# Retention values projected with tokens as rows, their mean taken off by ScalarE, and half a gate slot moved ahead of head 0's products

## The chip, the cores and the metric

One core of a Trainium2 chip runs the whole kernel. The metric is the device time in microseconds, the median of several executions; three of the kernel before took 2006.74 to 2007.55 us.

## What is computed

The kernel is a block of several stages for 512 tokens of width 1024, all in float32: attention with a compressed, a selected and a window branch ("nsa") beside a retention branch, their merge, two feed-forward parts, a second mixer and a cross-attention. The change is in the retention branch:

```
q_r, k_r: 4 heads of 128 (with rotary)      v_r: 4 heads of 256
o   = retention(q_r, k_r, v_r)              causal, scores times a decay; linear in v_r
mu  = mean(o, axis=-1); var = mean((o - mu) ** 2)
o   = (o - mu) * rsqrt(var + GN_EPS)        per token and head, over its 256 features
y_b = (o * silu(z_r)) @ w_ret_o
```

As o is linear in the values, the kernel takes the mean over the 256 features off the values, and o comes out with mean 0.

## The kernel before, in words

Activations lie with the features in the partitions and the 512 tokens in the free dimension. All weights come as one stream of slots of 128 x 1024 numbers (0.5 MB) through a ring of six raw slots, loaded by the DMA queue of SyncE, which waits for the semaphore `s_used` (slots used up). ScalarE makes the high part of a slot (`split_hi`, L578, tile w_hi, a ring of four), VectorE the low part (`split_lo`, L1078, w_lo), and TensorE multiplies three products for each of the 8 blocks of 128 rows: w_hi by act_hi, w_hi by act_lo, w_lo by act_hi (`gemm`, L1802, 24 matmuls of 512 columns). The results go in turn to two banks, ACC, and `s_acc` counts tiles that have been emptied. Slots are split three ahead of their use (AHEAD).

The stretch that matters runs from some 100 us to 360 us. First come 16 **attention units**: four head pairs p, with four blocks of 128 queries i each. A unit with i has i + 1 blocks of keys. Per unit TensorE turns the scaled probabilities (L1891, L1997), does the first one to three k blocks of one slot of the stage `ret_in` (the lead), then the scores of the next unit (L1964 to L1972), the products with the values (L2009 to L2014), and the rest of the slot. VectorE masks and finds maxima (L1348 to L1366), makes the sums and scales the probabilities (L1374 to L1384), and rotates a retention query or key (L1330 to L1337) where there is one. ScalarE does the exps (L762 to L769), takes the turned probabilities out of the banks (L774 to L779), empties a ret_in tile (`ret_in_leaves`, L755) and splits a slot. The four slots of a pair p are query, key and the two value tiles of retention head p.

Then comes **retention**, four heads h. Its order on TensorE, written out by hand: two times four transposes that turn the values of a head to tokens in the partitions (`ret_turn_values`, L1891 with ret_v), four score matmuls (L2032), eight products of values and decayed scores (L2039), the turn of the next head's values, gate slot 2h of the stage `z_ret` (24 matmuls), the variance (L2047), gate slot 2h + 1. VectorE: `centre_values` (L1399 to L1403: sums over the turned values, minus the mean, written to ret_v_tokens), the decay of the scores (L1417), splits, `gate_leaves` (L1409), the reciprocal of the root (L1424) and the scaling of the outputs. ScalarE: squares and copies of the outputs (L798, L800), splits, the root (L803). POOL only loads the decay table for each head, head 0's once the attention is out.

Of the kernel before, what the change touches and what calls it, by code (L numbers as in the profile page):

```python
# [11 lines left out]
ALU = mybir.AluOpType  # L12
# [187 lines left out]
def block_program(nc, xT, mem_t, w_all, params, consts, rope, decay, w_gate, w_dt, w1k, w1v, w2k, w2v, out_t):  # L200
    ctx = ExitStack()
    with ctx:
# [91 lines left out]
        RVT = place("ret_v_tokens", [P, SC, RET_DV], 52)  # L294
        RDEC = place("ret_decay", [P, S], 72)
        RMV = place("ret_v_sums", [P, 2, SC], 112)
        RMS = place("ret_v_sum", [P, SC], 112.25)
# [118 lines left out]
        def ret_v_bank(e):  # L416

            return (0, 2)[e]
# [149 lines left out]
        def _(act):  # L568
# [176 lines left out]
            def ret_in_leaves(p, s):  # L745


                act.wait_ge(s_used, SLOT0["ret_in"] + p * 4 + s + 1)
# [316 lines left out]
        def _(dve):  # L1065
# [284 lines left out]
            for p in range(NSA_PAIRS):  # L1350
                for i in range(SC):
# [15 lines left out]
                    if u:  # L1367
                        split_lo(SLOT0["ret_in"] + u - 1 + AHEAD)
# [21 lines left out]
            split_lo(SLOT0["ret_in"] + NSA_PAIRS * SC - 1 + AHEAD)  # L1390
# [3 lines left out]

            def centre_values(h):

                for e in range(2):
                    dve.wait_ge(sem("ret_v_turned"), h * 2 + e + 1)
                    ins = V.reduce_sum(RMV[:, e, :], PS[ret_v_bank(e)][:].rearrange("p (c f) -> p c f", c=SC), AX)  # L1399
                chain.link(ins)  # L1400
                chain.link(TT(RMS[:], RMV[:, 0, :], RMV[:, 1, :], ALU.add))
                for e in range(2):
                    STT(out=RVT[:, :, e * P:(e + 1) * P], in0=RMS[:].unsqueeze(2).broadcast_to([P, SC, P]),  # L1403
                        scalar=-1.0 / RET_DV, in1=PS[ret_v_bank(e)][:].rearrange("p (c f) -> p c f", c=SC), op0=ALU.mult,
                        op1=ALU.add).then_inc(sem("ret_v_tokens"), 1)
# [5 lines left out]
            centre_values(0)  # L1411
            for h in range(RET_HEADS):
# [6 lines left out]
                if h + 1 < RET_HEADS:  # L1419
                    centre_values(h + 1)  # L1420
# [348 lines left out]
        def _(pe):  # L1769
# [212 lines left out]

            nsa_scores(0)
            for p in range(NSA_PAIRS):
                for i in range(SC):
# [13 lines left out]
                    gemm("ret_in", u, HH, HL, ks=range(0, lead))  # L1999
# [20 lines left out]
            def ret_turn_values(h):  # L2020
                for e in range(2):
                    turn(ret_v_bank(e), RV[:, h * 2 + e, :], SC).then_inc(sem("ret_v_turned"), 1)
# [477 lines left out]
```

## Time and profile before

| what | value |
| --- | --- |
| median of 3 runs | 2007.41 us |
| the profiled execution | 2005.59 us, its span 2003.4 us |
| TensorE matmuls | 1958.6 us busy, 98% of the span |
| VectorE | 1128.3 us, 56% |
| ScalarE | 850.7 us, 42% |
| mean granted clock of TensorE | 0.995 |
| chain that ended last | TensorE 91%, VectorE 5%, ScalarE 2% |

TensorE is busy almost all the time, in every stage. The shares are averages over stages with other limits; what a change in the retention is worth has to be read from its own stretch, in the timeline, where each row is one instruction or a run of equal ones with its start and its duration, and in brackets the idle time ahead of it and what ended it.

### The profile page before, as it was taken

Reading aid. Unit: us, or ns where it says so; the run is one execution under the profiler, and the core shown is the slowest. Engines: PE = TensorE matmul, PEld = TensorE weight load, DVE = VectorE, ACT = ScalarE, POOL = GpSimd, SP = SyncE. Lnnn points to the kernel's source line nnn. Section 1 sums busy time; section 2 is a strip of 40 time slices with the busy share of each in tenths; the row PEclk is TensorE's granted clock in tenths of the full one; section 3 lists DMA queues with packets and bytes.
Section 4 is the critical chain, followed back from the end, with each engine's and each line's share of the span. In section 5 each row is a group of like instructions: output and inputs, shape, how many; then the busy total and the mean of one; then the engine's idle time right before and its main releaser. Section 6 shows DMA issues by size and latency. Waiting matters only on the chain.

```text
span 2003.4 us, 25728 instructions
## 1 busy us (share of the span) xinstructions
PE 1958.6 (98%) x10336; PEld 1591.7 (79%) x10336; DVE 1128.3 (56%) x1853; ACT 850.7 (42%) x1486; POOL 81.8 (4%) x99
## 2 busy tenths in 40 slices
PE   8999999999999999999999999999999999999997
PEld 6767777788888888888877777888898788888886
DVE  5567765644455444422637888885655465444323
ACT  4155532533444222222427777784435453222221
POOL 0000000000010000000200000011100020000000
PEclk9999999999999999999999999999999999999998
DMA  7111111223323222232221111113233222222231
GB/s 282 54 33 53 54 63 53 85 89 105 98 67 106 95 95 95 89 95 91 86 84 64 64 64 54 53 43 105 74 117 115 85 74 95 95 95 92 87 97 61
DMA packets 49430, 170.53 MB, mean 85 GB/s; under 512 B 5520, under 2 KB 8080, under 8 KB 48928
## 3 DMA queue, kind: packets, MB, share of 16 engines
q1 hardware_dynamic: 48816, 166.73, 25.5%
q0 software_dynamic: 496, 2.16, 0.3%
q8 instruction: 82, 1.34, 0.3%
q14 instruction: 36, 0.29, 0.0%
HBM read 166.77 MB, written 2.10 MB: 84 GB/s over the span
## 4 chain that ended last, share of the span: by engine, by line
PE 91%; DVE 5%; ACT 2%; issue 1%; DMA 0%; SPq 0%; DVEq 0%
PE acc L1802 58%; PE bank L1802 18%; PE bank L1891 2%; PE bank L2103 1%; PE acc L2303 1%; PE bank L1964 1%; PE bank L2138 1%; PE bank L2039 1%; DVE bank L1158 1%; PE bank L1937 1%; DVE w_lo L1078 1%; PE bank L2290 1%; PE bank L2324 1%; DVE residual L1164 1%; PE bank L1824 1%
## 5 line engine op out<-in xcount | busy, mean ns | idle before, releaser
L1078 DVE TENSOR_TENSOR w_lo<-w_raw,w_hi 128x1024 fp32r<-128x1024 f32 (+2 forms) x306 | 365.9, 1198 | 305.1 <-ACT w_hi L578 304.7
L1802 PE MATMUL acc<-act_hi,w_hi 128*128 128x512 f32 (+1 forms) x1160 | 457.9, 395 | 17.4 <-DVE w_lo L1078 9.6
L1802 PE MATMUL acc<-act_lo,w_hi 128*128 128x512 f32 (+1 forms) x1160 | 444.8, 383 | 0.0
L1802 PE MATMUL acc<-act_hi,w_lo 128*128 128x512 f32 (+1 forms) x1160 | 444.8, 383 | 0.0
L578 ACT ACTIVATE w_hi<-w_raw 128x1024 fp32r<-128x1024 f32 (+2 forms) x306 | 314.4, 1029 | 211.4 <-PE acc L1802 180.9
L1802 PEld LDWEIGHTS acc<-act_hi,w_hi 128*128 128x128 f32 x1160 | 218.5, 188 | 72.2 <-issue 17.4
L1802 PEld LDWEIGHTS acc<-act_hi,w_lo 128*128 128x128 f32 x1160 | 218.5, 188 | 46.9
L1802 PEld LDWEIGHTS acc<-act_lo,w_hi 128*128 128x128 f32 x1160 | 218.8, 189 | 45.4 <-issue 2.2
L1802 PE MATMUL bank<-act_hi,w_hi 128*128 128x512 f32 (+1 forms) x520 | 192.7, 370 | 1.2 <-DVE w_lo L1078 1.2
L1802 PE MATMUL bank<-act_lo,w_hi 128*128 128x512 f32 (+1 forms) x520 | 191.0, 367 | 0.0
L1802 PE MATMUL bank<-act_hi,w_lo 128*128 128x512 f32 (+1 forms) x520 | 190.9, 367 | 0.0
L1802 PE MATMUL acc<-ffn_lo,w_hi 128*128 128x512 f32 (+1 forms) x352 | 134.2, 381 | 0.0
L1802 PE MATMUL acc<-ffn_hi,w_lo 128*128 128x512 f32 (+1 forms) x352 | 134.2, 381 | 0.0
L1802 PE MATMUL acc<-ffn_hi,w_hi 128*128 128x512 f32 (+1 forms) x352 | 134.2, 381 | 0.0
L1802 PEld LDWEIGHTS bank<-act_hi,w_hi 128*128 128x128 f32 x520 | 97.8, 188 | 19.4 <-DVE w_lo L1078 1.4
L1802 PEld LDWEIGHTS bank<-act_lo,w_hi 128*128 128x128 f32 x520 | 97.8, 188 | 18.0 <-issue 0.2
L1802 PEld LDWEIGHTS bank<-act_hi,w_lo 128*128 128x128 f32 x520 | 97.8, 188 | 17.8
L602 ACT ACTIVATE ffn_hi<-product 128x512 fp32r<-128x512 f32 x44 | 27.8, 632 | 195.7 <-DVE product L1485 195.7
L1124 DVE TENSOR_TENSOR square_sum<-square_sum,evacuated 128x512 f32<-128x512 f32 (+1 forms) x47 | 31.1, 662 | 99.8 <-ACT evacuated L619 99.7
L838 ACT ACTIVATE evacuated<-evacuated 128x512 f32<-128x512 f32 x44 | 27.8, 632 | 121.4 <-DVE evacuated L1479 121.4
L1802 PEld LDWEIGHTS acc<-ffn_hi,w_lo 128*128 128x128 f32 x352 | 66.2, 188 | 14.2
L1802 PEld LDWEIGHTS acc<-ffn_lo,w_hi 128*128 128x128 f32 x352 | 66.1, 188 | 14.0
(452 smaller groups left out, 3012.3 us busy)
## 6 DMA issues: line engine op xcount, KB each, us to landing
w_raw<-w_all SPq DMA_DIRECT2D x282, 512.0 KB, 3.3
w_raw<-w_all SPq DMA_DIRECT2D x16, 384.0 KB, 3.1
residual<-xT SPq DMA_DIRECT2D x8, 256.0 KB, 7.7
cmp_w_k<-w1k SPq DMA_DIRECT2D x1, 2048.0 KB, 8.0
cmp_w_v<-w1v SPq DMA_DIRECT2D x1, 2048.0 KB, 12.2
w_raw<-w_all SPq DMA_DIRECT2D x8, 256.0 KB, 2.6
out_t<-residual SPq DMA_DIRECT2D x16, 128.0 KB, 1.7
ret_decay<-decay POOLq DMA_DIRECT2D x4, 256.0 KB, 3.2
```

The source lines that it names most:

```text
L578: A(WH[:, c % HI_RING, 0:nb * P], WR[:, c % RAW_RING, 0:nb * P], ACT.Copy).then_inc(s_hi, 1)
L602: A(dst, PR[:, j % 2, 0:n], ACT.Copy).then_inc(s_ph, 1)
L838: A(ev(up, t), ev(up, t), ACT.Silu).then_inc(sem("gate_made"), 1)
L1078: TT(WL[:, c % RAW_RING, 0:nb * P], WR[:, c % RAW_RING, 0:nb * P], WH[:, c % HI_RING, 0:nb * P].bitcast(F32), ALU.subtract).then_inc(s_lo, 1)
L1124: TT(SSQ[:, cols], SSQ[:, cols], ev(name, m)[:, cols], ALU.add).then_inc(s_fsq, 1)
L1158: STT(out=scaled_at(k), in0=FO[:, k, cols], scalar=factor, in1=PS[(4, 3)[h]][:, cols], op0=ALU.mult, op1=ALU.mult).then_inc(sem("branch_sc ...
L1164: TT(X[:, k, cols], X[:, k, cols], scaled_at(k), ALU.add).then_inc(s_x, 1)
L1802: ins = MM(bank[:, cols], w[:, at, k * P:(k + 1) * P], x, start=first and r == 0 and k == 0, stop=last and r == 2 and k == nb - 1)
L1824: ins = MM(bank[:, c * P:(c + 1) * P], RC[:, c:c + 1].broadcast_to([P, P]), ident, start=True, stop=True)
L1891: ins = TR(PS[bank][:, to + c * P:to + (c + 1) * P], src[:, c * P:(c + 1) * P], ident)
L1937: ins = MM(PS[n][:, j * 2 * N_CMP:(j + 1) * 2 * N_CMP], W1[t][:, b, j * P:(j + 1) * P], BLK[t][:, b, :], start=b == 0, stop=b == 15)
L1964: ins = MM(PS[2 * branch + hh][:, 0:kw], QK[rows, p, i * P:(i + 1) * P], QK[rows, 5 + branch, 0:kw], start=True, stop=True)
```

## The change

- The two value tiles of a head are no longer made with features as rows and turned. `ret_values` makes the activations the stationary operand and lets the weights of both value slots move (2 x 128 columns per k block), so that the result has tokens in the partitions: two tiles, each with two blocks of 128 tokens of 256 features. Both slots of a head are released together at the end of the second tile.
- `ret_in_leaves` empties such a tile in four ScalarE passes of 256 columns: two with scale -1/256 and a sum, which leave the negative mean, and two that add it to the values. They write ret_v_tokens of all four heads. `centre_values`, its tiles, and `ret_turn_values` are gone.
- Splits in the attention units: none in unit 3 (i = 3 of pair 0), from then on two slots ahead instead of three; the slot left over (z_ret + 2) is split behind the last value tile, on both engines ahead of head 0's decays.
- In head 0 the first half of gate slot 0 stands between the scores and the value products; the other half stays behind them.

```diff
-        RVT = place("ret_v_tokens", [P, SC, RET_DV], 52)
+        RVT = place("ret_v_tokens", [P, RET_HEADS, SC, RET_DV], 90)
+        RVM = place("ret_v_means", [P, RET_HEADS * SC], 127.25)
...
+        def ret_in_split(u):
+            return None if u == SC - 1 else SLOT0["ret_in"] + u + (AHEAD if u < SC else AHEAD - 1)
...
             def ret_in_leaves(p, s):
-                act.wait_ge(s_used, SLOT0["ret_in"] + p * 4 + s + 1)
+                bank = ACC[(TILE0["ret_in"] + s) % 2]
+                if s == 2:
+                    act.wait_ge(sem("ret_v_made"), p + 1)
+                else:
+                    act.wait_ge(s_used, SLOT0["ret_in"] + p * 4 + s + 1)
...
-                dst = EV[:, s, :] if s < 2 else RV[:, p * 2 + s - 2, :]
-                A(dst, ACC[(TILE0["ret_in"] + s) % 2][:], ACT.Copy).then_inc(s_acc, 1)
+                    A(EV[:, s, :], bank[:], ACT.Copy).then_inc(s_acc, 1)
+                    return
+                parts = [(p * SC + c, RVT[:, p, c, :], bank[:, c % 2 * RET_DV:(c % 2 + 1) * RET_DV])
+                         for c in (2 * s - 4, 2 * s - 3)]
+                for n, dst, made in parts:
+                    ins = A(dst, made, ACT.Copy, scale=-1.0 / RET_DV, accum_out=RVM[:, n:n + 1])
+                ins.then_inc(sem("ret_v_means"), 1)
+                act.wait_ge(sem("ret_v_means"), p * 2 + s - 1)
+                for n, dst, made in parts:
+                    ins = A(dst, made, ACT.Identity, bias=RVM[:, n:n + 1])
+                ins.then_inc(s_acc, 1)
...
-                    split_hi(SLOT0["ret_in"] + u + AHEAD)
+                    if ret_in_split(u) is not None:
+                        split_hi(ret_in_split(u))
...
             ret_in_leaves(NSA_PAIRS - 1, 3)
+            split_hi(SLOT0["z_ret"] + AHEAD - 1)
...
-            split_lo(SLOT0["ret_in"] + NSA_PAIRS * SC - 1 + AHEAD)
+            split_lo(ret_in_split(NSA_PAIRS * SC - 1))
+            split_lo(SLOT0["z_ret"] + AHEAD - 1)
...
-            centre_values(0)
...
-                if h + 1 < RET_HEADS:
-                    centre_values(h + 1)
...
+            def ret_values(p, part, steps):
+                c, tile = SLOT0["ret_in"] + 4 * p + 2, TILE0["ret_in"] + 4 * p + 2 + part
+                if steps[0] == 0:
+                    pe.wait_ge(s_lo, c + 2)
+                    pe.wait_ge(s_acc, tile - 1)
+                for j, k in (divmod(step, DK) for step in steps):
+                    out = acc_bank("ret_in", 4 * p + 2 + part)[:, j * RET_DV:(j + 1) * RET_DV]
+                    at = slice((2 * part + j) * P, (2 * part + j + 1) * P)
+                    for r, (w, ring, a) in enumerate(((WH, c % HI_RING, HH), (WL, c % RAW_RING, HH), (WH, c % HI_RING, HL))):
+                        ins = MM(out.rearrange("p (e f) -> p e f", e=2), a[:, k, at], w[:, ring:ring + 2, k * P:(k + 1) * P],
+                                 start=r == 0 and k == 0, stop=r == 2 and k == DK - 1)
...
-            pe.wait_ge(s_acc, TILE0["z_ret"])
...
-            ret_turn_values(0)
+            pe.wait_ge(sem("nsa_out"), NSA_PAIRS)
...
-                    if j == 2:
-                        pe.wait_ge(sem("ret_v_tokens"), h * 2 + 2)
...
                 if h:
                     pe.wait_ge(sem("ret_out"), h * 2)
+                else:
+                    gemm("z_ret", 0, HH, HL, half=0)
+                    pe.wait_ge(s_acc, TILE0["z_ret"])
...
-                if h + 1 < RET_HEADS:
-                    ret_turn_values(h + 1)
-                gemm("z_ret", 2 * h, HH, HL)
+                gemm("z_ret", 2 * h, HH, HL, half=None if h else 1)
```

How instructions move, as the two programs list them. TensorE, from the last matmuls of ret_in to the start of head 0's first gate slot, before:

```order
L1802 MATMUL acc<-act_hi,w_lo 128x512
L1891 MATMUL bank<-const_cols,ret_v 128x128 x8
L2032 MATMUL bank<-ret_qk 128x512
L2032 MATMUL bank<-ret_qk 128x384
L2032 MATMUL bank<-ret_qk 128x256
L2032 MATMUL bank<-ret_qk 128x128
L2039 MATMUL bank<-ret_scores,ret_v_tokens 128x512 x2
L2039 MATMUL bank<-ret_scores,ret_v_tokens 128x384 x2
L2039 MATMUL bank<-ret_scores,ret_v_tokens 128x256 x2
L2039 MATMUL bank<-ret_scores,ret_v_tokens 128x128 x2
L1891 MATMUL bank<-const_cols,ret_v 128x128 x8
L1802 MATMUL acc<-act_hi,w_hi 128x512
```

The same place in the changed program; the line of dots stands for nine more of the twelve gate matmuls:

```order
L1993 MATMUL acc<-w_hi,act_lo 128x256
L2049 MATMUL bank<-ret_qk 128x512
L2049 MATMUL bank<-ret_qk 128x384
L2049 MATMUL bank<-ret_qk 128x256
L2049 MATMUL bank<-ret_qk 128x128
L1802 MATMUL acc<-act_hi,w_hi 128x512
L1802 MATMUL acc<-act_lo,w_hi 128x512
L1802 MATMUL acc<-act_hi,w_lo 128x512
...
L2059 MATMUL bank<-ret_scores,ret_v_tokens 128x512 x2
L2059 MATMUL bank<-ret_scores,ret_v_tokens 128x384 x2
L2059 MATMUL bank<-ret_scores,ret_v_tokens 128x256 x2
L2059 MATMUL bank<-ret_scores,ret_v_tokens 128x128 x2
L1802 MATMUL acc<-act_hi,w_hi 128x512
```

The transposes of ret_v are gone on both sides of head 0's products, and twelve gate matmuls stand ahead of them. ScalarE, from the last attention unit into head 0, before:

```order
L779 ACTIVATE cmp_probs_t<-bank 31x256
L755 ACTIVATE ret_v<-acc 128x512
L578 ACTIVATE w_hi<-w_raw 128x1024
L789 ACTIVATE nsa_out<-bank 128x512
L755 ACTIVATE ret_v<-acc 128x512
L798 ACTIVATE evacuated<-bank 128x512 x2
```

And in the changed program:

```order
L791 ACTIVATE cmp_probs_t<-bank 31x256
L762 ACTIVATE ret_v_tokens,ret_v_means<-acc 128x256 x2
L766 ACTIVATE ret_v_tokens<-acc,ret_v_means 128x256 x2
L577 ACTIVATE w_hi<-w_raw 128x1024
L802 ACTIVATE nsa_out<-bank 128x512
L762 ACTIVATE ret_v_tokens,ret_v_means<-acc 128x256 x2
L766 ACTIVATE ret_v_tokens<-acc,ret_v_means 128x256 x2
L577 ACTIVATE w_hi<-w_raw 128x1024
L812 ACTIVATE evacuated<-bank 128x512 x2
```

Each of the two evacuations has become four instructions, and a split of a weight slot follows the last one.

## Rows read from the trace of the kernel before

**Rows 1.** busy time by stretch (us, then busy us of each engine (instructions), granted clock, DMA share, GB/s)

```profile
280.00:360.00 80.00, 80.00 (x329) 58.28 (x328) 47.05 (x58) 20.89 (x31) 1.62 (x3) 1.00 0.18 58
```

**Rows 2.** timeline, the end of the projections and the front of head 0 (start us, us, engine)

```profile
271.15 0.40 PE L1802 MATMUL acc<-act_lo,w_hi 128*128 128x512 f32 x1
...
274.18 0.40 PE L1802 MATMUL acc<-act_hi,w_lo 128*128 128x512 f32 x1
...
274.62 0.60 ACT L755 ACTIVATE ret_v<-acc 128x512 f32<-128x512 f32 x1 [3.09 <-PE acc L1802]
...
278.68 1.92 DVE L1417 SCALAR_TENSOR_TENSOR ret_scores<-bank,row_rstd,ret_decay 128x512 f32<-128x512 f32 x4
...
279.58 4.49 PE L2039 MATMUL bank<-ret_scores,ret_v_tokens 128*128 128x512 f32 x16
```

**Rows 3.** timeline, value products and first gate matmuls of heads 2 and 3

```profile
320.39 4.55 PE L2039 MATMUL bank<-ret_scores,ret_v_tokens 128*128 128x512 f32 x16
...
325.58 0.48 PE L1802 MATMUL acc<-act_hi,w_hi 128*128 128x512 f32 x1
...
338.56 2.32 PE L2032 MATMUL bank<-ret_qk 128*128 128x512 f32 x8
...
340.83 4.55 PE L2039 MATMUL bank<-ret_scores,ret_v_tokens 128*128 128x512 f32 x16
...
345.14 0.48 PE L1802 MATMUL acc<-act_hi,w_hi 128*128 128x512 f32 x1
```

**Rows 4.** timeline of the cross-attention's values, and its line's weight loads (ns min/median/max)

```profile
1516.13 0.28 PE L2303 MATMUL acc<-w_lo,mem_hi 128*128 128x256 f32 x1
...
1521.50 0.28 PE L2303 MATMUL acc<-w_hi,mem_lo 128*128 128x256 f32 x1
...
L2303 PEld LDWEIGHTS acc<-w_lo,mem_hi x64: 187/188/190, 1516.0 to 1557.9; 128*128 128x128 f32 x64
```

**Rows 5.** timeline, ScalarE passes of 256 columns in the cross-attention

```profile
1509.92 0.38 ACT L1028 ACTIVATE xa_k<-acc 128x256 f32<-128x256 f32 x1 [1.51 <-PE acc L1802]
...
1517.74 0.47 ACT L1033 ACTIVATE xa_probs<-bank,xa_neg_max 128x256 f32<-128x256 f32 x1 [2.35 <-DVE xa_neg_max L1743]
...
1518.11 0.19 ACT L1033 ACTIVATION_READ_ACCUMULATOR xa_probs<-bank,xa_neg_max 128x1 f32 x1
...
1518.20 0.47 ACT L1033 ACTIVATE xa_probs<-bank,xa_neg_max 128x256 f32<-128x256 f32 x1
```

**Rows 6.** timeline, second and third attention unit of pair 1 (pairs count from 0)

```profile
150.93 0.58 ACT L755 ACTIVATE ret_v<-acc 128x512 f32<-128x512 f32 x1
...
151.40 1.04 ACT L578 ACTIVATE w_hi<-w_raw 128x1024 fp32r<-128x1024 f32 x1
...
152.72 0.47 ACT L762 ACTIVATE nsa_probs<-bank,nsa_neg_max 128x256 f32<-128x256 f32 x1 [0.27 <-DVE nsa_neg_max L1358]
...
154.31 0.48 ACT L766 ACTIVATE nsa_probs<-bank,nsa_neg_max 128x256 f32<-128x256 f32 x1 [0.57 <-DVE nsa_neg_max L1366]
...
160.92 0.49 DVE L1348 TENSOR_TENSOR bank<-bank,const_cols 128x128 f32<-128x128 f32 x2
...
167.66 0.41 DVE L1381 TENSOR_SCALAR nsa_probs<-nsa_probs,nsa_weights 128x384 f32<-128x384 f32 x1
...
168.16 1.64 PE L1891 MATMUL bank<-const_cols,nsa_probs 128*128 128x128 f32 x12
```

**Rows 7.** the page's groups, one line (busy, mean ns of one, idle before)

```profile
L1078 DVE TENSOR_TENSOR w_lo<-w_raw,w_hi 128x1024 fp32r<-128x1024 f32 (+2 forms) x306 | 365.9, 1198 | 305.1 <-ACT w_hi L578 304.7
```

**Rows 8.** timeline behind head 0's value products

```profile
287.19 1.28 ACT L803 ACT_TABLE_LOAD   x1
...
290.37 1.88 PE L2047 MATMUL bank<-evacuated,const_cols 128*128 128x512 f32 x4
...
292.28 0.60 ACT L803 ACTIVATE tmp_a<-bank 128x512 f32<-128x512 f32 x1 [3.82 <-PE bank L2047]
```

More of the change, by code:

```diff
@@ L414, in ret_score_bank @@
             return PS[(5, 1, 0, 2)[j]]
-        def ret_v_bank(e):
-            return (0, 2)[e]
+        def ret_in_split(u):
+            return None if u == SC - 1 else SLOT0["ret_in"] + u + (AHEAD if u < SC else AHEAD - 1)
         def tile_ended(name, s):
@@ L1366, in _ @@
                     TS(NM[:, 0:2], MX[:, 0:2], -NSA_SCALE, None, ALU.mult).then_inc(sem("nsa_win_max"), 1)
-                    if u:
-                        split_lo(SLOT0["ret_in"] + u - 1 + AHEAD)
+                    if u and ret_in_split(u - 1) is not None:
+                        split_lo(ret_in_split(u - 1))
                     turned = rotated_at(p, i)
@@ L1389, in _ @@
                         ret_rotate_sum(*turned)
-            split_lo(SLOT0["ret_in"] + NSA_PAIRS * SC - 1 + AHEAD)
+            split_lo(ret_in_split(NSA_PAIRS * SC - 1))
+            split_lo(SLOT0["z_ret"] + AHEAD - 1)
             z_ret = SLOT0["z_ret"]
[L1395 to L1405, printed above, removed]
             def gate_leaves(m):
@@ L1981, in nsa_scores, with ret_in @@
                 cmp_scores(p, i).then_inc(sem("nsa_win_scored"), 1)
+            def ret_values(p, part, steps):
[9 more added lines that the diff above has]
+                                 start=r == 0 and k == 0, stop=r == 2 and k == DK - 1)
+                if steps[-1] == 2 * DK - 1 and part:
+                    ins.then_inc(s_used, 2)
+                elif steps[-1] == 2 * DK - 1:
+                    ins.then_inc(sem("ret_v_made"), 1)
+            def ret_in(p, i, ks):
+                if i < 2:
+                    gemm("ret_in", p * SC + i, HH, HL, ks=ks)
+                else:
+                    ret_values(p, i - 2, range(2 * ks.start, 2 * ks.stop))
             nsa_scores(0)
@@ L1998, in _ @@
                     ins.then_inc(sem("nsa_win_turned"), 1)
-                    gemm("ret_in", u, HH, HL, ks=range(0, lead))
+                    ret_in(p, i, range(0, lead))
                     pe.wait_ge(sem("nsa_sel_t"), u + 1)
@@ L2015, in _ @@
                     ins.then_inc(sem("nsa_pv"), 1)
-                    gemm("ret_in", u, HH, HL, ks=range(lead, DK))
-            pe.wait_ge(s_acc, TILE0["z_ret"])
-            def ret_turn_values(h):
-                for e in range(2):
-                    turn(ret_v_bank(e), RV[:, h * 2 + e, :], SC).then_inc(sem("ret_v_turned"), 1)
-            ret_turn_values(0)
+                    ret_in(p, i, range(lead, DK))
+            pe.wait_ge(sem("nsa_out"), NSA_PAIRS)
             pe.wait_ge(sem("ret_roped"), 2 + 8)
@@ L2035, in _ @@
                     pe.wait_ge(sem("ret_out"), h * 2)
+                else:
+                    gemm("z_ret", 0, HH, HL, half=0)
+                    pe.wait_ge(s_acc, TILE0["z_ret"])
                 for j in range(SC):
@@ L2038, in _ @@
                     for e in range(2):
-                        ins = MM(PS[3 + e][:, j * P:S], RVT[:, j, e * P:(e + 1) * P], RSM[:, j, 0:S - j * P],
+                        ins = MM(PS[3 + e][:, j * P:S], RVT[:, h, j, e * P:(e + 1) * P], RSM[:, j, 0:S - j * P],
                                  start=j == 0, stop=j == SC - 1)
                 ins.then_inc(sem("ret_pv"), 1)
-                if h + 1 < RET_HEADS:
-                    ret_turn_values(h + 1)
-                gemm("z_ret", 2 * h, HH, HL)
+                gemm("z_ret", 2 * h, HH, HL, half=None if h else 1)
                 pe.wait_ge(sem("ret_sq"), h * 2 + 2)
```

2 lines of the change are left out of this document (removed).

## The prediction, made before the changed kernel had run

> **What bounds the kernel now.** I read the busy time by stretches first. From 280 to 360 us, the retention stage, TensorE is busy for all 80.00 us, while VectorE has 47.05 and ScalarE 20.89 [rows 1]. Time comes off there only if TensorE gets less to do, or if a hole in its work is filled; what VectorE saves counts for nothing by itself. The timeline then shows where the hole is. The last matmul of the value projections is issued at 274.18, those of 512 columns follow each other every (274.18 - 271.15) / 13 = 0.233 us (the two rows are the 2nd and the 15th of one run), so TensorE is free at 274.41. The first value product of head 0 starts at 279.58 [rows 2]. In these 5.17 us lie the turning of head 0's values and its four score matmuls; the rest is waiting, for VectorE, which takes off the mean and only starts on the decay of head 0's scores at 278.68 [rows 2]. So the way to look is: TensorE's work per head, then the front, then who else gets the work that TensorE loses.
>
> **The turns go.** Head 2, which turns the next head's values behind its products, takes 325.58 - 320.39 = 5.19 us from its first value product to the first gate matmul. Head 3, which turns nothing, takes 345.14 - 340.83 = 4.31 [rows 3]. A turn of eight transposes costs 0.88. Three go from behind the products of heads 0 to 2: 3 x 0.88 = 2.64 us, all of it on the path, as TensorE never stops there [rows 1]. The fourth is in the front.
>
> **The projection with tokens as rows.** Per head 48 matmuls of 512 moving columns become 96 of 256, the same columns, with 48 weight loads more (192 in all). The trace has just this form in the cross-attention's values: from the 2nd to the 48th matmul 1521.50 - 1516.13 = 5.37 us, 46 steps of 0.1167, which is half of 0.233 [rows 4]. Cost: 0, since 96 x 0.1167 = 48 x 0.233 = 11.2. The weight load is recorded with 188 ns each [rows 4], longer than the 117 ns of the step, so these loads are hidden. The Trainium skill (TensorE: Matmul & The Clock Gate, section on the mechanism of packing small matmuls) has a rule against this change: a weight load overlaps with running matmuls only when its row group is another one, and here all loads use all rows. By that rule every added load would be laid bare, and the sum would turn into a loss; rows 4 speak against it.
>
> **The front of head 0.** Now TensorE goes from the last value matmul straight into the four scores, 340.83 - 338.56 = 2.27 us [rows 3], then half a gate slot, 12 x 0.233 = 2.80, and is at the first value product at 274.41 + 2.27 + 2.80 = 279.48. VectorE has to be ready by then. Its chain starts where ScalarE begins to empty the last values, 274.62 [rows 2]. One evacuation is now four passes of 256 columns. A plain copy of that size takes 0.38 us; a pass with a bias column takes 0.47, and one with a sum is followed by a read of the accumulator of 0.19, started 0.10 before the pass ends, as the next pass is before the read ends (1517.74, 1518.11, 1518.20) [rows 5]. So: second sum pass after 0.28 + 0.09 = 0.37, its read ends at 0.84, and the first bias pass, which needs the sums, can't start before that; with the bias passes at 0.85 and 1.22 the next instruction comes at 1.6. Before it came after 151.40 - 150.93 = 0.47 [rows 6]. The four passes cost ScalarE 1.13 us more each time, eight times. Then the split of slot z_ret + 2, which is new behind them: 1.04 on ScalarE [rows 6] and, 1.2 on VectorE, the mean of w_lo [rows 7]. That is 274.62 + 1.6 + 1.04 = 277.3, and VectorE turns to the decays at about 278.5, against 278.68 before. A value product followed 0.90 behind this (279.58 - 278.68 [rows 2]), hence 279.4. TensorE, at 279.5, is the later of the two, by a hair. The front takes 5.1 us instead of 5.17: gain 0.1. It now holds 2.80 us of gate work that head 0 doesn't have to do behind its products: gain 2.80.
>
> Behind these products the variance matmul comes 2.8 + 0.9 us sooner. ScalarE's table load, which stands before the root, ends 287.19 + 1.28 = 288.47; the variance matmul was issued at 290.37 and the root started 1.91 later, at 292.28 [rows 8]. Sooner by 3.7, the root could start at 288.6. The table load is just out of the way: nothing lost. VectorE's three rows of work on the mean fall away beside TensorE's work: 0.
>
> **What ScalarE gives back.** In the attention units that carry the projection, ScalarE has slack mostly, but not in the second unit of each later head pair: there the exps of the selected keys started at 152.72, those of the window at 154.31 [rows 6]. With 1.13 more ahead of them: 150.93 + 1.6 = 152.5, the split of a weight slot, about 0.97 to the next start, 153.5, two passes of 0.46, and the window's exps start at 154.42, 0.11 late. In the third unit VectorE starts its masks without any idle time at 160.92, its last needed scaling ends 167.66 + 0.41 = 168.07, and TensorE starts its transposes at 168.16 [rows 6]: no slack, so what VectorE is late there, TensorE is late. Three pairs x 0.11 = 0.33 us lost. The first unit of a later pair (one block of keys, short passes) I take as covered; at the first boundary between pairs ScalarE has no weight split ahead of it at all. For this term the bounds are 0 (the extra passes fit) and 3 x 0.9 = 2.7 (each row of four passes takes 0.8 more than I put together from other lines' rows); I take 0.33, as the passes have near rows.
>
> The weight stream: values release two slots together, so one slot's split is left out in the fourth unit and all later ones run one slot less ahead. Each of these splits still stands at least one unit before its first reader: 0. POOL's decay loads wait for the decays, as before, and shift with them.
>
> **Sum.** 2.64 + 0.10 + 2.80 - 0.33 = 5.2 us less. The profiled execution took 2005.6 (span 2003.4), the median of the runs is 2007.4, 1.8 above it. So the span should be 1998.2, the profiled execution 2000.4, and against the median **2002.2 us**, 0.26% less. A measurement of this kernel can tell about 0.2%, 4.0 us, from no change.
>
> **Rivals.**
> A. **ScalarE's four passes become the wait.** They are on both of VectorE's tight chains, the third unit of three pairs and the front. For it: the margin in the front is 0.1 us, that in the second units is negative already. Against it: all durations have near rows. If the four passes take 0.5 more than 1.6, each of three pairs loses 0.5 and the front 0.4: 5.2 - 1.9 = 3.3 us gained, 2004.1. With 0.8 more it is 5.2 - 3.1 = 2.1, 2005.3. Both within 0.2%, as is everything from 0.3 us more on.
> B. **The added weight loads are not hidden** (the slower side). The value units hold 192 loads more. If each costs x, the sum is 5.2 - 192x: even at x = 27 ns, slower by over 0.2% from 48 ns on, and with the whole recorded 0.188 us [rows 4] 36.1 - 5.2 = 31 us slower, 2038. For it: these loads sit between other work, in short leads of 6 or 12 matmuls, not in an uninterrupted stretch as in rows 4. Against it: rows 4, where weights are moving and activations stationary in the same way. This is the mechanism that the rule of the Trainium skill named above (TensorE: Matmul & The Clock Gate) would bring about.
> C. **The half gate slot gains nothing**: if the front were bound by VectorE's chain far behind TensorE, or if head 1's decays came late, since the reciprocal behind head 0 starts from the root, and the root can't start before 288.5. Then it is the turns and the idle time that go in part: 5.2 - 2.8 = 2.4 us, 2005.0. Against it: the sums above, with margins of 0.1 and 0.15 us; a small part of it (0.2 to 0.4) is likely enough.
>
> **How the numbers follow.** Forecast 0.76, A 0.12, C 0.06, B 0.06. The forecast's own spread: the transitions between kinds of matmuls and the drift between measurements, 0.5 to 1 us each way, thus 2001.0 to 2003.4. To leave no more than 2 in 10 out I go up through the milder half of A and C: 2001.0 to 2004.6. Faster by over 0.2%: the forecast, 0.76, and little of A: 0.77. Within 0.2%: 0.18. Slower: B less its mild part, 0.05.
>
> **What would show it.** In the profile after: no transposes of ret_v; value matmuls of 256 columns every 0.117 us; the first value product of head 0 5.1 us after the end of the value matmuls, with 12 gate matmuls before it; each head's cycle 20.44 - 0.88 = 19.6 us long (head 2 to head 3: 340.83 - 320.39 before [rows 3]); the four passes filling 1.6 us of ScalarE; in the third units TensorE's transposes 0.1 late. Wrong I am if value matmuls step at more than 0.125 us, if the decays of head 0 start after 278.9 counted on the old clock, or if the attention units together grow by more than 1 us.

## The result, and the profile after

The changed kernel takes 2000.87 us, the median of 6 runs (1999.62 to 2001.26), beside 2007.27 for the kernel before in the same comparison (6 runs, 2006.24 to 2007.55). The ratio is 0.9968, with a 95% interval of 0.9958 to 0.9979: 6.4 us or 0.32% faster. The forecast was 2002.2, 5.2 us less, and its range ended at 2001.0; the measured time lies 0.13 us below that end. The profiled execution of the changed kernel took 2001.26 us, its span 1999.1, against 2005.59 and 2003.4 before.

The page of the changed kernel, its line of busy times (busy us, share of the span, instructions), has TensorE at 1955.4 us, 3.2 less than before, and ScalarE at 857.5, 6.8 more:

```profile
PE 1955.4 (98%) x10496; PEld 1598.8 (80%) x10496; DVE 1117.6 (56%) x1833; ACT 857.5 (43%) x1526; POOL 81.8 (4%) x99
```

Busy time by stretch, the changed kernel, for the stretch of [rows 1]. TensorE still has no idle time in 80 us, VectorE has 41.33 of work where it had 47.05:

```profile
280.00:360.00 80.00, 80.00 (x315) 57.52 (x314) 41.33 (x46) 21.83 (x31) 1.61 (x3) 1.00 0.22 66
```

The timeline of the changed kernel, from the end of the value projection to head 0's products, which answers to [rows 2]:

```profile
275.92 0.28 PE L1993 MATMUL acc<-w_lo,act_hi 128*128 128x256 f32 x1
...
276.04 0.28 PE L1993 MATMUL acc<-w_hi,act_lo 128*128 128x256 f32 x1
...
276.15 2.32 PE L2049 MATMUL bank<-ret_qk 128*128 128x512 f32 x8
...
276.35 0.38 ACT L762 ACTIVATE ret_v_tokens<-acc 128x256 f32<-128x256 f32 x1 [3.09 <-PE acc L1993]
...
276.63 0.19 ACT L762 ACTIVATION_READ_ACCUMULATOR ret_v_tokens<-acc 128x1 f32 x1
276.72 0.38 ACT L762 ACTIVATE ret_v_tokens<-acc 128x256 f32<-128x256 f32 x1
276.99 0.20 ACT L762 ACTIVATION_READ_ACCUMULATOR ret_v_tokens<-acc 128x1 f32 x1
...
277.22 0.84 ACT L766 ACTIVATE ret_v_tokens<-acc,ret_v_means 128x256 f32<-128x256 f32 x2
277.95 1.06 ACT L577 ACTIVATE w_hi<-w_raw 128x1024 fp32r<-128x1024 f32 x1
...
278.23 0.48 PE L1802 MATMUL acc<-act_hi,w_hi 128*128 128x512 f32 x1
...
279.04 1.22 DVE L1092 TENSOR_TENSOR w_lo<-w_raw,w_hi 128x1024 fp32r<-128x1024 f32 x1 [5.64 <-ACT w_hi L577]
...
280.18 1.66 DVE L1419 SCALAR_TENSOR_TENSOR ret_scores<-bank,row_rstd,ret_decay 128x512 f32<-128x512 f32 x3
...
280.88 0.40 PE L1802 MATMUL acc<-act_hi,w_lo 128*128 128x512 f32 x1
...
281.12 0.62 PE L2059 MATMUL bank<-ret_scores,ret_v_tokens 128*128 128x512 f32 x1
```

The scores stand right behind the last value matmul: 276.04 + 0.117 is 276.15 within a hundredth. No transpose of ret_v is left. ScalarE's four passes run from 276.35 to the next start at 277.95, 1.60 us. VectorE gets its split at 279.04 and the decays at 280.18. The twelve gate matmuls are there, the last at 280.88, and the first value product follows at 281.12: 4.97 us behind the end of the value matmuls, where it was 5.17. There is no wait of TensorE left here, and hardly one of VectorE's chain: the last gate matmul would be through at 280.88 + 0.233 = 281.11, and 281.12 - 280.18 = 0.94 is about the time in which a product followed the decays before, too (0.90). Both chains end within 0.04 us of each other. Of the 4.97 us the scores take 278.23 - 276.15 = 2.08, less than the 2.27 of [rows 3], where products follow them.

The source line of the new value matmuls in the changed kernel (ns min/median/max, first and last start):

```profile
L1993 PEld LDWEIGHTS acc<-w_hi,act_hi x128: 186/188/190, 129.1 to 275.7; 128*128 128x128 f32 x128
...
L1993 PE MATMUL acc<-w_hi,act_lo x128: 274/280/282, 129.5 to 276.0; 128*128 128x256 f32 x128
```

The weight loads have the 188 ns of [rows 4] and the matmuls, 276.04 - 275.92, the step of 0.12.

The timeline of the changed kernel, products and first gate matmuls of heads 1 to 3, for [rows 3]:

```profile
297.83 4.55 PE L2059 MATMUL bank<-ret_scores,ret_v_tokens 128*128 128x512 f32 x16
302.14 0.48 PE L1802 MATMUL acc<-act_hi,w_hi 128*128 128x512 f32 x1
...
317.41 4.55 PE L2059 MATMUL bank<-ret_scores,ret_v_tokens 128*128 128x512 f32 x16
321.72 0.48 PE L1802 MATMUL acc<-act_hi,w_hi 128*128 128x512 f32 x1
...
336.99 4.55 PE L2059 MATMUL bank<-ret_scores,ret_v_tokens 128*128 128x512 f32 x16
```

Every head now goes from its products to the gate in 4.31 us, and a cycle takes 336.99 - 317.41 = 19.58 us instead of 20.44.

To see where the time went I cut each span at marks that both kernels have: the first transposes of the compressed branch's probabilities (first and last unit) and the first value product of each head.

| us | before | after | difference |
| --- | --- | --- | --- |
| start to the first unit's mark | 106.38 | 107.68 | +1.30 |
| first unit to last unit | 159.76 | 160.19 | +0.43 |
| last unit to head 0's products | 13.44 | 13.25 | -0.19 |
| head 0 to head 1 | 20.37 | 16.71 | -3.66 |
| head 1 to 2, head 2 to 3 | 20.44 + 20.44 | 19.58 + 19.58 | -1.72 |
| head 3's products to the end | 1662.57 | 1662.11 | -0.46 |
| span | 2003.4 | 1999.1 | -4.3 |

The three rows of the front and the heads give -5.57 us, in front of the changed stretch 1.7 are lost in this pair of executions, and behind it 0.5 are gained. Of the 1.7 only some 0.2 us, in the units, come back in other executions. The 0.5 lie in the last few microseconds of the kernel. Its last matmuls of L1824 in the execution of the kernel before, and in a second execution of the same kernel (e0, below):

```profile
1993.31 1.22 PE L1824 MATMUL bank<-const_cols,row_rstd 128*128 128x128 f32 x4 [0.46 <-DVE row_rstd L1119]
1994.20 0.74 PE L1824 MATMUL bank<-const_cols,row_rstd 128*128 128x128 f32 x4 [0.46 <-DVE row_rstd L1119]
```

They take 1.22 us in one and 0.74 in the other; the granted clock in 1992 to 1996 us is 0.60 and 0.84. Three of the profiled executions of this study have the 1.22 or 1.23, two of kernels without the change and one of a kernel with it, and these three take 1662.53 to 1662.57 us from head 3's products to the end, against 1661.9 to 1662.1 in most of the others. So the clock takes 0.5 us at the very end in some executions, with the change and without it.

### The profile page after: what moved, and what is told of

Read it like the earlier page. It is cut to its first block, busy times and chain, and to the rows that moved or that the text cites. A ratio compares the mean times of both kernels' runs of the same rounds, so it can differ in the third digit from the quotient of the medians.

```text
span 1999.1 us, 26070 instructions
## 1 busy us (share of the span) xinstructions
PE 1955.4 (98%) x10496; PEld 1598.8 (80%) x10496; DVE 1117.6 (56%) x1833; ACT 857.5 (43%) x1526; POOL 81.8 (4%) x99
## 3 DMA queue, kind: packets, MB, share of 16 engines
q0 software_dynamic: 496, 2.16, 0.3%
## 4 chain that ended last, share of the span: by engine, by line
PE 91%; DVE 5%; ACT 2%; issue 1%; DMA 0%; SPq 0%; DVEq 0%
PE acc L1802 56%; PE bank L1802 18%; PE acc L1993 2%; PE bank L1891 2%; PE bank L2121 1%; PE acc L2321 1%; PE bank L1964 1%; PE bank L2156 1%; PE bank L2059 1%; DVE bank L1172 1%; PE bank L1937 1%; DVE w_lo L1092 1%; PE bank L2308 1%; PE bank L2342 1%; DVE residual L1178 1%
## 5 line engine op out<-in xcount | busy, mean ns | idle before, releaser
L1802 PE MATMUL acc<-act_hi,w_hi 128*128 128x512 f32 (+1 forms) x1096 | 431.6, 394 | 17.9 <-DVE w_lo L1092 9.7
L1802 PE MATMUL acc<-act_hi,w_lo 128*128 128x512 f32 (+1 forms) x1096 | 419.7, 383 | 0.0
L1802 PE MATMUL acc<-act_lo,w_hi 128*128 128x512 f32 (+1 forms) x1096 | 419.6, 383 | 0.0
L1802 PEld LDWEIGHTS acc<-act_hi,w_hi 128*128 128x128 f32 x1096 | 206.6, 188 | 70.0 <-issue 16.7
L1802 PEld LDWEIGHTS acc<-act_hi,w_lo 128*128 128x128 f32 x1096 | 206.5, 188 | 44.3
L1802 PEld LDWEIGHTS acc<-act_lo,w_hi 128*128 128x128 f32 x1096 | 206.8, 189 | 42.9 <-issue 2.2
L1802 PEld LDWEIGHTS acc<-ffn_hi,w_hi 128*128 128x128 f32 x352 | 66.1, 188 | 14.3
```

The costliest lines, as they stand in the source:

```text
L1802: ins = MM(bank[:, cols], w[:, at, k * P:(k + 1) * P], x, start=first and r == 0 and k == 0, stop=last and r == 2 and k == nb - 1)
```

## The experiments

Each kernel was timed beside the kernel before in the same series; ratios are to that. There were four series (the expectations name them calls), and the kernel before had a median of 2006.71, 2007.43, 2006.75 and 2006.51 us in them.

### How well both kernels repeat

Both kernels unchanged, for the size that a difference must have.

> The kernel before once more, against itself. Both the stage account (the change is worth 5.4 us in the retention stretch and nothing elsewhere) and the rival (the median moved by 6.4, so 1 us more is somewhere else) expect a ratio of 1.000 within 0.0005. What this run gives is the profile: in the profile of the kernel before, the first unit's cmp_probs transposes start at 106.38, in that of the changed kernel at 107.68, ahead of all changed code. If that is only how the first loads arrive, a second profile of the same program moves this mark by up to some 1.5 us, and the mark 266.14 minus 106.38 = 159.76 stays within 0.1.

> The changed kernel once more. Stage account: unit marks 107.68 to 267.87 (160.19 us) and value products 281.12, 297.83, 317.41, 336.99 repeat within 0.1 as differences, the first mark moves on its own, and the ratio against before over more runs comes nearer to 5.4 us (0.9973) than to 6.4 (0.9968). Rival: the start is shorter in this program for a reason of its own; then the ratio stays at 0.9968 or below and the first mark lies some 1 us before that of the kernel before.

> The changed kernel a third time, beside the others of this call on one chip. Theory of the clock: 6 to 7 us below the kernel before, as in the two measurements so far. Rival (both earlier distances were a sampling error): 5.3 us within 0.4.

The kernel before: 2006.41 us, ratio 1.0 (0.9991 to 1.0009). The changed one: 1999.53, 0.9966 (0.9953 to 0.9978), and in the fourth series 1999.88, 0.9968 (0.9956 to 0.998). So the distance of the medians is 6.4, 7.2 and 6.6 us in three comparisons, and is not the luck of one, though each of the three intervals still holds a ratio of 0.9974, 5.3 us. But the changed stretch repeats to some hundredths: front and three heads take 74.69 and 74.68 in two executions of before, 69.12, 69.09 and 69.10 in three of the changed kernel. That is 5.6 us, and the rest has another place. Two expectations missed: from the first to the last unit the two kernels were to repeat within 0.1 us, and moved by 0.68 (159.76 to 160.44) and 0.19 (160.19 to 160.00), most of it in the first unit (10.39 to 11.15, 10.66 to 10.54); and the distance of the medians was to shrink towards 5.4 us and did not.

How far one execution can lie from the next is seen best in the second series. Of the 27 executions of the kernel before, 6 had a mean granted clock of 0.997 and took 2004.18 to 2004.99 us, the other 21 had 0.995 and took 2006.69 to 2009.59. No execution of the changed kernel had 0.997: 12 of its 17 had 0.996 and 5 had 0.995, where of 109 of the kernel before 95 had 0.995. The mean also counts the last microseconds, in which TensorE has little left to do, so it is no measure of time lost.

### The half gate slot taken back out

The changed kernel with all of gate slot 0 behind the products:

```diff
-                    gemm("z_ret", 0, HH, HL, half=0)
...
-                gemm("z_ret", 2 * h, HH, HL, half=None if h else 1)
+                gemm("z_ret", 2 * h, HH, HL)
```

> The changed kernel with the half gate slot put back behind the value products of head 0. Theory: TensorE then waits in the front, because VectorE's decays still start behind the last weight split; the first value product comes where it came before within 0.2 us, and the 2.8 us of gate work stand behind the products again: 2.8 us slower than the changed kernel, 2.6 us faster than before (ratio 0.9987). Rival (the half slot gains nothing, since the front is bound elsewhere): same as the changed kernel within 0.5 us.

Measured: 2004.35 us, 0.999 (0.9981 to 0.9998), that is 4.8 more than the changed kernel in the same series, where 2.8 were expected. The idle time is the expected one, but the products behind it take longer. The timeline of this kernel:

```profile
273.77 2.32 PE L2049 MATMUL bank<-ret_qk 128*128 128x512 f32 x8
278.69 6.20 PE L2058 MATMUL bank<-ret_scores,ret_v_tokens 128*128 128x512 f32 x16 [2.60 <-DVE ret_scores L1419]
284.64 0.48 PE L1802 MATMUL acc<-act_hi,w_hi 128*128 128x512 f32 x1
```

And its busy time by stretch (the number behind POOL's is the granted clock of TensorE):

```profile
280.00:284.00 4.00, 4.00 (x10) 1.98 (x10) 0.00 (x0) 0.00 (x0) 0.54 (x1) 0.75 0.18 66
```

TensorE waits 2.60 us, and behind that the granted clock is 0.75 of full speed in 280 to 284, so part of it at 1.2 GHz, where the stretch of [rows 1] has 2.4 GHz throughout; the products take 284.64 - 278.69 = 5.95 instead of 4.31. So the half slot is worth 2.8 us of cover, and 1.64 more, since the work in the gap keeps the clock up. My theory had only the first.

### The half gate slot alone

The kernel before with the half slot ahead of head 0's products, and everything else as it was:

```diff
+                else:
+                    gemm("z_ret", 0, HH, HL, half=0)
...
-                gemm("z_ret", 2 * h, HH, HL)
+                gemm("z_ret", 2 * h, HH, HL, half=None if h else 1)
```

> The kernel before with only the half gate slot moved, between the scores and the value products of head 0. Theory: the wait of TensorE stands ahead of the third score matmul, for ret_v_tokens, so the half slot stands behind the wait and fills nothing: value products start 2.8 us later and the gate slot behind them is 2.8 us shorter; 0 gained within 0.3 us (ratio 1.000). Rival (the half slot fills the front's idle time by itself): 1 to 2 us faster than before.

Measured: 2006.35 us, 0.9999 (0.999 to 1.0008). The front grows from 13.44 to 16.22, head 0 to head 1 shrinks from 20.37 to 17.58. The timeline of this kernel shows why:

```profile
275.10 1.09 PE L1891 MATMUL bank<-const_cols,ret_v 128*128 128x128 f32 x8 [0.69 <-ACT ret_v L755]
276.03 1.67 PE L2032 MATMUL bank<-ret_qk 128*128 128x512 f32 x4
278.65 0.92 PE L2032 MATMUL bank<-ret_qk 128*128 128x256 f32 x4 [0.95 <-DVE ret_v_tokens L1403]
279.33 0.48 PE L1802 MATMUL acc<-act_hi,w_hi 128*128 128x512 f32 x1
```

The kernel before has the same two waits, in its timeline:

```profile
275.27 1.09 PE L1891 MATMUL bank<-const_cols,ret_v 128*128 128x128 f32 x8 [0.69 <-ACT ret_v L755]
276.20 1.67 PE L2032 MATMUL bank<-ret_qk 128*128 128x512 f32 x4
278.82 0.92 PE L2032 MATMUL bank<-ret_qk 128*128 128x256 f32 x4 [0.95 <-DVE ret_v_tokens L1403]
```

In both kernels the waits are ahead of the turn and among the scores, in front of the place of the half slot; the second is for VectorE, which still has to write ret_v_tokens. The half slot covers nothing there. It gains only with the values by token, which move the wait behind the scores: of the change's two parts neither brings the 2.80 alone.

### Does the kernel before lose clock in the front?

The 1.2 us by which the change did better than forecast could be a loss of clock that it mends, in the front of the kernel before, which has idle times of 0.69 and 0.95 us there. I filled them with matmuls that feed nothing, three ahead of the turn and four ahead of the third score:

```diff
+            def fill(bank, n):
+                for _ in range(n):
+                    MM(PS[bank][:], HH[:, 0, 0:P], HL[:, 0, :], start=True, stop=True)
...
+            fill(3, 3)
...
+                        if h == 0:
+                            fill(3, 4)
```

> The kernel before, with seven matmuls of 512 columns that feed nothing, in the two waits of TensorE ahead of head 0's values: three ahead of the turn, four ahead of the third score matmul. They take no more time than the waits, 0.69 and 0.95 us. Theory of the clock: some executions of the kernel before lose TensorE's full clock in this front, as the one without the half slot did in its profile, where the products of head 0 took 6.0 us instead of 4.3; that is where the median moved by 1 us more than the stage marks. Then this kernel is 0.5 to 1 us faster than before, with the marks of the profile unchanged. Rival (the waits of the kernel before are too short to cost it the clock, and the 1 us lies in the start and the other stages): same as before within 0.3 us.

2007.39 us, 1.0001 (0.9992 to 1.0009), and the front takes 13.43. It was to be 0.5 to 1 us faster by the theory, which falls: these two waits with work between them cost nothing but themselves.

The same filling in the kernel without the half slot, eleven matmuls where it stood:

```diff
-                    gemm("z_ret", 0, HH, HL, half=0)
+                    fill(3, 11)
```

> The changed kernel without the half gate slot ahead, its wait of 2.6 us filled with eleven matmuls of 512 columns that feed nothing. Theory of the clock: the product rows of head 0 take 4.3 us again at a granted clock of 1.00, and the kernel is 1.7 us faster than the same without the filling (2004.35), 2002.6. Rival (the slow products come from something else, such as the missing gate matmuls or the decays): 2004.3 as before, products 6 us.

2002.54 us, 0.998 (0.9971 to 0.9989), 2.0 us better by the ratios than without them (1.7 expected). The timeline and the busy times of this kernel:

```profile
277.14 2.77 PE L2045 MATMUL bank<-act_lo,act_hi 128*128 128x512 f32 x11
279.99 4.55 PE L2063 MATMUL bank<-ret_scores,ret_v_tokens 128*128 128x512 f32 x16
284.30 0.48 PE L1802 MATMUL acc<-act_hi,w_hi 128*128 128x512 f32 x1
```

```profile
280.00:284.00 4.00, 4.00 (x13) 2.41 (x14) 1.01 (x3) 0.00 (x0) 0.54 (x1) 1.00 0.18 61
```

The products are back at 4.31 and the clock at 1.00. The front is the same as without the filling (13.21 and 13.20), and head 0's cycle goes from 21.22 back to 19.58, so the 1.64 us are the clock's.

### Slower passes of ScalarE

To price rival A, each evacuation of values gets two more passes of 256 columns in front, into a tile that nobody reads:

```diff
+                for j, (n, dst, made) in enumerate(parts):
+                    A(SCR[:, j, :], made, ACT.Identity, bias=PA[:, 0:1])
```

> The changed kernel with two more ScalarE passes of 256 columns (0.75 us) in every evacuation of a value tile, written to a scratch tile. It tells how far rival A is: ScalarE's work is on VectorE's chain in the second and third unit of three pairs and in the front. Rule of the prediction: 3 x 0.75 + 0.65 = 2.9 us slower than the changed kernel, with the front longer by 0.7 and each of the three second-to-third unit steps by 0.7. Rival (the units have slack beyond what was read): under 1.5 us slower.

2003.17 us, 0.9982 (0.9974 to 0.9991), by the ratios 2.8 us slower than the changed kernel (0.9968), where 2.9 were expected. The first sum pass starts 0.73 us behind the added ones. The front loses 0.68. In the units, each later pair loses 0.62 from its first to its second unit and 0.10 from there to the third: 3 x 0.72 = 2.16, together 2.84, close to what was expected, though I had looked for the loss in the third unit only. The timeline of this kernel has the new wait in the second unit of pair 1, for VectorE's scaling, which waits for the exps:

```profile
159.39 1.32 PE L1894 MATMUL bank<-const_cols,nsa_probs 128*128 128x128 f32 x8 [0.17 <-DVE nsa_probs L1398]
```

The spans are 3.8 us apart; the other 0.9 is 0.56 in the first unit and 1.38 far behind, less 1.04 ahead of the first mark. The 1.38 go with the clock; for the 0.56 see the next section. At 1348.69, in the SSD mixer, TensorE waits 1.62 us for ssd_x_decayed, as in the executions of before and of the changed kernel. Timeline, and busy times by stretch:

```profile
1348.69 0.94 PE L2256 MATMUL bank<-ssd_x_decayed,ssd_b_tokens 128*128 128x128 f32 x6 [1.62 <-DVE ssd_x_decayed L1678]
```

```profile
1350.00:1356.00 6.00, 6.00 (x35) 5.04 (x36) 5.60 (x12) 2.21 (x3) 1.53 (x2) 0.74 0.16 27
```

In this execution the clock falls behind the wait, to 0.74; in those of before and of the changed kernel it stays at 1.00. Of the twelve profiled executions with this wait open it falls in two, this one and that of the half slot alone. The stretch behind head 3 takes 1663.49 and 1663.44 with the fall and 1661.9 to 1662.1 without it in most of the others.

### The waits outside the change, filled

Two places are left that have to do with neither part of the change. One is the SSD mixer's wait. The other is the first attention unit, where TensorE waits 4.4 us for the probabilities. Busy times of the changed kernel by stretch:

```profile
96.00:104.00 8.00, 4.83 (x43) 4.14 (x42) 3.24 (x16) 2.57 (x7) 0.00 (x0) 0.76 0.01 2
104.00:112.00 8.00, 5.33 (x28) 3.66 (x28) 3.22 (x14) 3.04 (x12) 0.00 (x0) 0.60 0.00 0
```

The changed kernel with 4 and 16 matmuls that feed nothing in these first waits:

```diff
+            fill(5, 4)
...
+            fill(5, 16)
```

> The changed kernel with 4 + 16 matmuls that feed nothing in TensorE's waits around the first unit's scores, where the profile shows a granted clock of 0.50 from about 100 to 109 us. Theory: the clock stays up or comes back sooner, the first turns, lead and scores run at full clock, and the kernel is 1 to 2 us faster than the changed one. Rival (VectorE and ScalarE set the first unit's end anyway, or the filling itself delays the turns): within 0.5 us.

1998.49 us, 0.9958 (0.9944 to 0.9971), the fastest kernel of the study, by the ratios 2.0 us faster than the changed one. Its busy times by stretch:

```profile
96.00:104.00 8.00, 7.35 (x51) 5.55 (x50) 3.79 (x19) 3.52 (x12) 0.00 (x0) 1.00 0.01 2
104.00:112.00 8.00, 6.92 (x44) 5.00 (x45) 5.43 (x20) 4.44 (x16) 0.00 (x0) 1.00 0.00 0
```

The clock stays at 1.00, and the way from the first to the second unit takes 9.38 us. Unfilled it took 10.39 to 11.33 in five executions of the kernel before and of it with edits elsewhere, and 10.44 to 11.22 in seven of the changed kernel and its variants: 1.0 to 2.0 us go to the clock there, another amount each time.

Then the SSD mixer alone, in both kernels, seven matmuls (`fill(3, 7)`) ahead of its wait:

> The kernel before with seven matmuls of 512 columns that feed nothing in the last unit of the SSD stage, where TensorE waits 1.6 us for ssd_x_decayed and where two of ten profiles show a lowered granted clock behind the wait (1.3 to 1.4 us longer). Theory: this dip, which comes in some executions only, makes up the 1 us by which the medians differ more than the stage marks; then this kernel's median is some 1 us below that of before (about 2006) and its executions spread less. Rival (the dip is as rare in the kernel before as in the others): same as before within 0.4 us.

> The changed kernel with the same filling in the SSD stage. Theory: the changed kernel had the dip less often, so it gains less than 0.4 us, and stands 5.5 us below the filled kernel before. Rival: the distance stays at 6.4 us or more; then the 1 us isn't in this dip.

2006.04 us (0.9997, 0.9988 to 1.0006) and 2000.45 (0.9968, 0.9956 to 0.998), a distance of 5.6, as expected. The kernel before is 0.7 us faster by the medians, between the theory's 1 and the rival's 0.4; neither kernel is made faster by more than the interval, so what that place costs a typical execution is not shown.

Both places in both kernels, and in the next series once more, with the start alone in the kernel before:

> The kernel before with both fillings, that of the SSD stage and the 4 + 16 matmuls around the first attention unit's scores. With the clock at its full level there too, 1.2 us faster in the units and up to 0.5 ahead of them than with the SSD filling alone. Theory: 2004 to 2004.5.

> The changed kernel with both fillings. It should be the fastest of all, 1998.3 or a little less, and with the clock steady in both programs the distance to the filled kernel before should be the stage marks' 5.5 us within 0.4. Rival: 6.4 us or more, so that the last us lies in something that neither filling reaches, the first loads for example.

> The kernel before with the filling around the first unit's scores alone. The marks give 1.2 us for the units and at most 0.5 ahead of them, 1.7. Theory of the clock: more than the marks, 2 to 3 us, since some executions of the kernel before keep the low clock longer than the profiled ones did. Rival: 1.2 to 1.7 us.

> The kernel before with both fillings once more: 3.4 us below the kernel before, within 0.5, and executions within 1 us of each other but for a few.

> The changed kernel with both fillings once more. Theory of the clock: 5.3 us below e14 within 0.5, while e12 stands 6 us or more below the kernel before. Rival (something else makes up the last us): 6.2 us or more below e14.

| kernel | filled | us | ratio (95%) |
| --- | --- | --- | --- |
| before | both | 2003.38 | 0.9984 (0.9975 to 0.9993) |
| changed | both | 1998.76 | 0.9961 (0.9949 to 0.9974) |
| before | start | 2003.74 | 0.9987 (0.9978 to 0.9995) |
| before | both, again | 2003.26 | 0.9984 (0.9975 to 0.9993) |
| changed | both, again | 1999.26 | 0.9964 (0.9952 to 0.9977) |

With both waits filled the kernels are 4.6 and 4.0 us apart. With the first one open they were 5.6 (third series, the mixer's wait filled) and 6.6 (fourth series, both open). Filling it brings the kernel before 2.7 and 2.8 us (2006.04 to 2003.38, 2006.51 to 2003.74), the changed one 1.7 and 0.6 (2000.45 to 1998.76, 1999.88 to 1999.26). In the last of these the mixer's wait was filled too, which in the kernel before made 0.5 more (2003.74 to 2003.26), less than the interval. So with the first wait filled the medians lie 1.0 to 2.6 us nearer to each other.

The expectations missed on the other side now: 5.5 us within 0.4 and 5.3 within 0.5 had been expected of the filled kernels, 4.6 and 4.0 came. What the filling brings the kernel before was as expected in the fourth series (2.8 us for 2 to 3 with the start alone, 3.25 for 3.4 with both) and more in the third (2003.38 us for 2004 to 2004.5). Part of the shortfall lies outside the kernels' spans. The time of an execution is 2.1 or 2.2 us longer than its span in all other runs, but up to 3.3 and 3.1 us longer in the two runs of the changed kernel with both waits filled. The medians of the spans are 4.8 and 4.5 us apart there (2001.2 to 1996.4, 2001.1 to 1996.6), against 6.6 in the fourth series with the waits open (2004.3 to 1997.7).

The traces do not show the kernels nearing each other: from L1948, a projection ahead of the first unit, to the last unit the kernel before goes from 169.0 to 167.2 us on average, the changed one from 169.2 to 167.45, a gain of 1.8 for either.

These kernels have a steady clock, and so they show what ScalarE's longer passes cost the units. Between the marks of successive units both have 9.37 or 9.38 in the first; from the second to the third unit of each later pair it is 10.80 to 10.82 before and 10.85 or 10.86 after; other differences are 0.04 at most. In sum 158.64 to 158.66 us against 158.87 to 158.91: 0.25.

## Why the prediction missed by a little

By its own steps:

- **The turns go**, 3 x 0.88: measured 3 x 0.86, seen in the two cycles of 19.58 where 20.44 had been.
- **The projection with tokens as rows, 0**: right. 384 loads of 188 ns stand behind a step of 0.117 us. The rule of the Trainium skill (TensorE: Matmul & The Clock Gate, section on the mechanism of packing small matmuls) would have laid them bare; the trace disagrees with it, here in leads of 6 and 12 matmuls as in [rows 4]. The steps between the marks of the units that hold the value tiles are 12.14 and 9.85 us, as before (12.14 and 9.84). Rival B is out.
- **The front, 0.10**: measured 0.19, as the scores take 2.08 us there and not 2.27. **The half gate slot, 2.80**: measured 3.66 in head 0's cycle less the turn's 0.86, 2.80. Put back behind the products it costs more, 4.45 by the marks of front and head 0, as the clock falls in the gap that it leaves.
- **Four passes in 1.6 us**: 1.60 in the front. **The table load just out of the way**: head 1's products come 16.71 behind head 0's, so it held nothing.
- **ScalarE gives back 0.33**: measured 0.25, of it 3 x 0.05 in the third units, where I had put 3 x 0.11. Rival A did not come; its rule, what the passes take longer times three pairs and once in the front, was right when tried with 0.75 us.
- **Rival C** did not come either, but its condition is what the kernel before has: the half slot alone gains nothing.

The sum of these terms, 5.57 - 0.25 = 5.3 us, stands beside 5.2, and 5.2 of 2007.4 us is a ratio of 0.9974, inside the measured interval. **The step that failed is the last one: setting the sum against the median, with "the drift between measurements, 0.5 to 1 us each way"**, and so the low end 1.2 us under the forecast. It put at nothing what the stretches outside the change do to a median. The medians lie 6.4, 7.2 and 6.6 apart, 1.1 to 1.9 more than the changed stretch gives. The trace of before had shown a reason to distrust that step. Its busy times by stretch around the first unit:

```profile
96.00:100.00 4.00, 2.53 (x29) 2.12 (x28) 0.92 (x5) 1.56 (x2) 0.00 (x0) 0.80 0.02 4
100.00:104.00 4.00, 1.00 (x5) 0.71 (x3) 2.60 (x14) 1.97 (x10) 0.00 (x0) 0.50 0.00 0
104.00:108.00 4.00, 2.63 (x9) 1.79 (x9) 1.70 (x9) 1.40 (x6) 0.00 (x0) 0.50 0.00 0
```

The granted clock is 0.80 in 96 to 100 us and 0.50 in 100 to 108. The prediction left this stretch out, since the change doesn't touch it. That unit varies by 0.9 us from one profiled execution of the kernel before to the next (10.39 to 11.33). An allowance of 2 us for it instead of 1.2 would have let the range begin at about 2000.

What is shown: in the profiled executions of the two kernels, filled or not, the changed stretch and the units behind the first give 5.3 us, so the 1.1 to 1.9 us are not in the terms of the sum; and the medians no longer lie more than 5.3 us apart once the first unit's wait is filled. What is not: why the kernel before should lose more there than the changed one, and whether it does. Its five profiled executions with that wait open take 10.8 us for the unit on average, the four of the changed kernel 10.8 too. The spans of the profiled executions, one of each run, are 5.8 us apart with it open (means of five and of four) and 5.7 with it filled (three and three), so filling it changes the distance of the medians and not that of the traces. A difference between kernels in how often or how long the clock falls would fit, and the 0.996 of most executions of the changed kernel speaks for it; medians that scatter by half a microsecond each would fit too, and each interval holds 5.3. No run tells the two apart, and the cause of the excess stays open.

## What to carry to other kernels

Where a chain of hand-overs holds up the busiest engine, cover for the gap is worth something only if the wait stands at that place: the same half slot brought 0 in one order of the work and 2.8 in the other. Price idle time of TensorE with the clock behind it, for 2.6 us of waiting cost 1.6 more in the products that followed. And look at the clock over the whole span before you set the width of a range, also where the change does nothing.

## What the runs showed of the hardware that was not expected

- Behind a wait of 2.60 us the granted clock was 0.75 in the next 4 us; behind waits of 0.69 and 0.95 us with matmuls between them it was 1.00. Behind one of 1.62 us it fell in two of twelve profiled executions (0.74 over 6 us in one of them) and not in the other ten (1.00), at the same place of the code.
- Matmuls that feed nothing, put into a wait, kept the clock at 1.00 here and cost no time of their own: the fronts were 13.20 and 13.21 without and with eleven of them, and around the first unit 20 of them save 1.0 to 2.0 us of it. The chain that TensorE waits for was still the longer one there: of the 4.4 us of waiting 1.18 are left in its trace.
